# Seven block products instead of eight in the 512-token feed-forward blocks

## What was changed

The 512-column blocks are computed as 2 x 2 block products with seven products instead of eight (the Strassen-Winograd scheme). The columns are split into latent and context (256 each), the inner dimension into two halves, and the output rows into a and b (up), or two neighbouring output tiles (down). Each product has 256 columns, four tiles deep for up. The width of g is treated in two halves of 12 and 10 tiles (`HALVES`): up chunks of the first half, then four down chunks over that half (two output tiles each, products six tiles deep), then the same for the second half (five deep). SP's bytes stay the same.

VectorE forms three of the weight operands and replaces a fourth's slot in the ring by a sum (`weight_sums`, four operations of 512 columns for up, 768 or 640 for down, one chunk ahead), forms the sums of the moving operands (`moving_sums`, once per block for h with 1024 columns, once per pair of tiles for g with 256), and combines the seven results. ScalarE copies the first product (M1) to SBUF and applies the Silu to the two halves of a in place. The order on TensorE is M1, M2, M6, M5, M7, M3, M4, all through the rotating eight banks; M6 waits for the weight sums. In the first chunk M1 and M2 wait for single tiles of h, M6 for the sums of h.

The loops are unrolled on all engines. The last block, 256 columns wide, keeps its products (`ffn_narrow`, unrolled). The adaLN dots go to three blocks: in (0, 0) two and one tile a chunk by turns for up and three for each down chunk, in (0, 1) one and two, in (1, 0) one and one or two; 57, 38 and 33 tiles. Bias, gains and gates move to the turns between up and down, and for the third norm to the start of the mixer. `norm` (0, 0) and (0, 2) form the first chunk's weight sums ahead of the reciprocal on VectorE. Buffers in `R` are laid out anew.

```diff
+HALVES = (12, 10)
+DOWNS = [n * 256 for n in HALVES]
...
+ADA = {(0, 0): ([2, 1] * 11, [3] * 8), (0, 1): ([1] * FT, [2] * 8), (1, 0): ([1] * FT, [2, 1, 1, 1, 2, 1, 1, 2])}
...
+            def seven(c, key, nk, left, right, ready):
+                sums = w_sum[c % 2][:, 0:3 * nk * P].rearrange("p (s k n) -> p s k n", s=3, k=nk)
+                products = (("M1", left[0], right["11"]), ("M2", left[1], right["21"]), ("M6", sums[:, 0], right["T2"]),
+                            ("M5", left[2], right["T1"]), ("M7", sums[:, 1], right["T3"]),
+                            ("M3", sums[:, 2], right["22"]), ("M4", left[3], right["T4"]))
+                for name, weight, moving in products:
+                    if name == "M6":
+                        w_summed.wait(pe, c)
+                    b = bank(key + (name,))
+                    for k in range(nk):
+                        ready(name, k)
+                        last = mm(ps[b][:, 0:S], weight[:, k, :], moving[k], start=k == 0, stop=k == nk - 1)
+                    last.then_inc(ps_full[b], 1)
+                used(c, key + ("M4",))
...
+                lo, hi = hT[:, 0:n, :], hT[:, n:DT, :]
+                right = {"11": [lo[:, k, 0:S] for k in range(n)], "21": [hi[:, k, 0:S] for k in range(n)],
+                         "22": [hi[:, k, S:T] for k in range(n)], "T3": [lo[:, k, S:T] for k in range(n)],
+                         "T1": [h_sum[:, 0, k, :] for k in range(n)], "T2": [h_sum[:, 1, k, :] for k in range(n)],
+                         "T4": [h_sum[:, 2, k, :] for k in range(n)]}
+                for hf in range(2):
+                    for j in range(HALVES[hf]):
+                        def h_is_ready(name, k):
+                            if (hf, j) == (0, 0):
+                                if name in ("M1", "M2"):
+                                    h_ready.wait(pe, (l, w, k if name == "M1" else n + k))
+                                elif name == "M6" and k == 0:
+                                    h_sums.wait(pe, (l, f))
+                        c = chunk_at[l, ("up", f, hf)] + j
+                        wt = weights(c)[:, 0:UP_CHUNK].rearrange("p (q k n) -> p q k n", q=4, k=n)
+                        seven(c, ("up", l, f, hf, j), n, [wt[:, i] for i in range(4)], right, h_is_ready)
...
+                    for j in range(DT // 2):
+                        def g_is_ready(name, k):
+                            if j == 0:
+                                if name in ("M1", "M2"):
+                                    g_lat.wait(pe, (l, f, hf, 2 * k + (name == "M2")))
+                                elif name == "M6":
+                                    g_sums.wait(pe, (l, f, hf, k))
+                        c = chunk_at[l, ("down", f, hf)] + j
+                        wt = weights(c)[:, 0:DOWNS[hf]].rearrange("p (q k n) -> p q k n", q=4, k=m)
+                        seven(c, ("down", l, f, hf, j), m, [wt[:, i] for i in range(4)], g_right, g_is_ready)
...
+            def load_ada(at, n):
+                g = sum(ada_loads) % 2
+                if ada_loads[g]:
+                    sp.wait_ge(ada_used[g], ada_loads[g])
+                sp.dma_start(ada_buf[g][:, 0:n, :], dram["ada"][at:at + n, :, :].rearrange("n p d -> p n d"))\
+                    .then_inc(ada_landed[g], 16)
+                ada_loads[g] += 1
+                return at + n
...
+                        for hf in range(2):
+                            for j in range(HALVES[hf]):
+                                if (l, f, hf) != (0, 1, 0) or j > 1:
+                                    load(chunk_at[l, ("up", f, hf)] + j)
+                                at = load_ada(at, up_tiles.pop(0))
+                            for j in range(DT // 2):
+                                load(chunk_at[l, ("down", f, hf)] + j)
+                                at = load_ada(at, down_tiles.pop(0))
...
+                earlier = [None, None]
+                for hf in range(2):
+                    for kind, n in (("up", HALVES[hf]), ("down", DT // 2)):
+                        for j in range(n):
+                            s, key = (chunk_at[l, (kind, f, hf)] + j) % 2, (kind, l, f, hf, j)
+                            src = full(act, key + ("M1",))
+                            if earlier[s]:
+                                act.wait_ge(*freed(earlier[s] + ("M6",)))
+                            do(A(part[s][:, 0, :], src[:, 0:S], ACT.Copy), freed(key + ("M1",)))
+                            earlier[s] = key
+                            if kind == "up":
+                                act.wait_ge(*freed(key + ("M2",)))
+                                do(A(pre[s][:, 0:S], pre[s][:, 0:S], ACT.Silu), activated.of((l, f, hf, j, 0)))
+                                act.wait_ge(*freed(key + ("M3",)))
+                                do(A(pre[s][:, S:T], pre[s][:, S:T], ACT.Silu), activated.of((l, f, hf, j, 1)))
...
+                if (l, w) in ((0, 0), (0, 2)):
+                    weight_sums(chunk_at[l, ("up", w // 2, 0)])
...
+            def weight_sums(c):
+                l, key, _ = order[c]
+                nk = DT // 2 if key[0] == "up" else HALVES[key[2]] // 2
+                dve.wait_ge(landed[c % 2], 16 * (c // 2 + 1))
+                q = ring[:, c % 2, 0:4 * nk * P].rearrange("p (q n) -> p q n", q=4)
+                s = w_sum[c % 2][:, 0:3 * nk * P].rearrange("p (s n) -> p s n", s=3)
+                do(tt(s[:, 1, :], q[:, 0, :], q[:, 2, :], ALU.subtract))
+                then(tt(q[:, 2, :], q[:, 2, :], q[:, 3, :], ALU.add))
+                then(tt(s[:, 0, :], q[:, 2, :], q[:, 0, :], ALU.subtract))
+                do(tt(s[:, 2, :], q[:, 1, :], s[:, 0, :], ALU.subtract), w_summed.of(c))
+            def moving_sums(b11, b12, b21, b22, t1, t2, t4, event):
+                do(tt(t1, b12, b11, ALU.subtract))
+                then(tt(b12, b22, b12, ALU.subtract))
+                then(tt(t2, b22, t1, ALU.subtract))
+                do(tt(t4, b21, t2, ALU.subtract), event)
...
+                do.settle()
+                h_ready.wait(dve, (l, 2 * f, DT - 1))
+                moving_sums(hT[:, 0:n, 0:S], hT[:, 0:n, S:T], hT[:, n:DT, 0:S], hT[:, n:DT, S:T],
+                            h_sum[:, 0], h_sum[:, 1], h_sum[:, 2], h_sums.of((l, f)))
+                up_tiles, down_tiles = (list(n) for n in ADA[l, f])
+                at = FIRST + sum(map(ada_count, FAST[:FAST.index((l, f))]))
+                for hf in range(2):
+                    for j in range(HALVES[hf]):
+                        c = chunk_at[l, ("up", f, hf)] + j
+                        s, key = c % 2, ("up", l, f, hf, j)
+                        s1, u2, u3 = part[s][:, 0, :], part[s][:, 1, :], part[s][:, 2, :]
+                        src = full(dve, key + ("M2",))
+                        dve.wait_ge(*freed(key + ("M1",)))
+                        do(tt(pre[s][:, 0:S], src[:, 0:S], s1, ALU.add), freed(key + ("M2",)))
+                        weight_sums(c + 1)
+                        src = full(dve, key + ("M6",))
+                        then(tt(u2, src[:, 0:S], s1, ALU.add), freed(key + ("M6",)))
+                        m5 = full(dve, key + ("M5",))
+                        do(tt(pre[s][:, S:T], m5[:, 0:S], u2, ALU.add))
+                        src = full(dve, key + ("M7",))
+                        then(tt(u3, src[:, 0:S], u2, ALU.add), freed(key + ("M7",)))
+                        do(tt(b_ctx[s], m5[:, 0:S], u3, ALU.add), freed(key + ("M5",)))
+                        at = ada_group(l, f, at, up_tiles.pop(0))
+                        src = full(dve, key + ("M3",))
+                        do(tt(pre[s][:, S:T], src[:, 0:S], pre[s][:, S:T], ALU.add), freed(key + ("M3",)))
+                        src = full(dve, key + ("M4",))
+                        then(tt(u3, src[:, 0:S], u3, ALU.add), freed(key + ("M4",)))
+                        activated.wait(dve, (l, f, hf, j, 0))
+                        do(tt(g_s[:, j, 0:S], u3, pre[s][:, 0:S], ALU.mult), g_lat.of((l, f, hf, j)))
+                        activated.wait(dve, (l, f, hf, j, 1))
+                        do(tt(g_s[:, j, S:T], b_ctx[s], pre[s][:, S:T], ALU.mult))
+                        if j % 2:
+                            do.settle()
+                            p = j // 2
+                            moving_sums(g_s[:, j - 1, 0:S], g_s[:, j - 1, S:T], g_s[:, j, 0:S], g_s[:, j, S:T],
+                                        g_sum[:, p, 0, :], g_sum[:, p, 1, :], g_sum[:, p, 2, :], g_sums.of((l, f, hf, p)))
...
+                        c = chunk_at[l, ("down", f, hf)] + j
+                        s, key = c % 2, ("down", l, f, hf, j)
+                        s1, u2, u3 = part[s][:, 0, :], part[s][:, 1, :], part[s][:, 2, :]
+                        g0, g1 = gate_s[:, l, 2 * f, 2 * j, :], gate_s[:, l, 2 * f, 2 * j + 1, :]
+                        x0l, x0c = xT[:, 2 * j, 0:S], xT[:, 2 * j, S:T]
+                        x1l, x1c = xT[:, 2 * j + 1, 0:S], xT[:, 2 * j + 1, S:T]
```

(22 more changed lines are left out.)

328 lines of the change are left out of this document (172 added, 156 removed).

## The computation

```python
def adaln(x, g, shift, scale):
    return rmsnorm(x, g) * (1 + scale) + shift

def swiglu(h, w13, w2):                      # w13: 1024 x 5632, w2: 2816 x 1024
    a, b = jnp.split(h @ w13, 2, axis=-1)
    return (jax.nn.silu(a) * b) @ w2

def half_ffn(y, m, idx, norm, w13, w2):
    return y + 0.5 * m[idx + 2] * swiglu(adaln(y, norm, m[idx], m[idx + 1]), w13, w2)
...
    mod = jnp.split((jax.nn.silu(c) @ p['ada_w'] + p['ada_b'])[:, None, :], N_MOD, axis=-1)
    mod_c = jnp.split((jax.nn.silu(c_ctx) @ p['ada_w'] + p['ada_b'])[None, None, :], N_MOD, axis=-1)
    x = half_ffn(x, mod, 0, p['ffn1_norm'], p['ffn1_w13'], p['ffn1_w2'])
    xc = half_ffn(xc, mod_c, 0, p['ffn1_norm'], p['ffn1_w13'], p['ffn1_w2'])
```

## Baseline

| | us |
|---|---|
| median of 3 runs | 3273.93 |
| lowest and highest run | 3269.82 and 3276.47 |
| profiled execution, first to last instruction | 3273.4 |
| first up pass to last down pass, three 512-token blocks | 457.4, 457.8, 456.6 |
| mean granted TensorE clock, share of 2.4 GHz | 0.939 |

### One profiled run, no edit

How to read it: one execution, slowest core, us unless ns; L and a number is a source line. 1 busy time by engine, 2 the same in 40 slices (tenths; PEclk the granted TensorE clock), 3 DMA queues, 4 the chain that set the end, 5 groups by cost and what they waited for, 6 DMA issues and landing times.

```text
span 3273.4 us, 22679 instructions
## 1 busy us (share of the span) xinstructions
PE 2990.8 (91%) x8784; PEld 1620.4 (50%) x8784; DVE 1096.0 (33%) x1952; ACT 473.7 (14%) x757; POOL 0.2 (0%) x4
## 2 busy tenths in 40 slices
PE   4999998999696799989999989999989867699999
PEld 1444443545462344434444434444437635288788
DVE  6444302177656501125555010000023744511100
ACT  2000001133213300010000010000012321210210
POOL 0000000000000000000000000000000000000000
PEclk6999999999787799999999999999999977699999
DMA  5444321211100022124554112222112210034343
GB/s 222 170 171 172 121 83 52 77 65 36 68 1 19 1 77 77 64 103 173 192 192 175 70 56 77 77 77 83 70 52 103 74 68 0 20 116 142 128 158 137
DMA packets 49711, 312.64 MB, mean 96 GB/s; under 512 B 4336, under 2 KB 5360, under 8 KB 24944
## 3 DMA queue, kind: packets, MB, share of 16 engines
q1 hardware_dynamic: 49648, 311.78, 26.7%
HBM read 310.72 MB, written 1.05 MB: 95 GB/s over the span
## 4 chain that ended last, share of the span: by engine, by line
PE 86%; DVE 10%; issue 2%; ACT 2%; DMA 0%; SPq 0%; DVEq 0%; ACTq 0%
PE ps L342 33%; PE ps L361 16%; PE ps L374 8%; PE ps L636 8%; PE ps L640 4%; PE ps L649 3%; DVE R L1292 2%; PE ps L407 2%; PE ps L532 1%; PE ps L521 1%; DVE R L995 1%; PE ps L493 1%; PE ps L389 1%; PE ps L322 1%; PE ps L600 1%
## 5 line engine op out<-in xcount | busy, mean ns | idle before, releaser
L342 PE MATMUL ps<-hT,ring 128*128 128x512 f32 (+1 forms) x2816 | 1068.5, 543 | 49.8 <-DVE hT L1037 42.6
L342 PEld LDWEIGHTS ps<-hT,ring 128*128 128x128 f32 x2816 | 539.1, 192 | 579.2 <-issue 560.3
L361 PE MATMUL ps<-R,ring 128*128 128x512 f32 (+1 forms) x1408 | 530.2, 539 | 5.1 <-DVE R L1059 5.1
L361 PEld LDWEIGHTS ps<-R,ring 128*128 128x128 f32 x1408 | 267.2, 190 | 268.2 <-issue 259.1
L374 PE MATMUL ps<-hT,ring 128*128 128x512 f32 (+1 forms) x960 | 350.3, 524 | 23.9 <-issue 23.9
L995 DVE CUSTOM_DVE_ANT_0 R<-R 128x1024 f32<-128x1024 f32 x288 | 333.7, 1220 | 5.5 <-DMA R<-in_ada 5.3
L1059 DVE TENSOR_TENSOR R<-R,ps 128x512 f32 (+1 forms) x88 | 54.7, 622 | 740.6 <-PE ps L342 740.6
L374 PEld LDWEIGHTS ps<-hT,ring 128*128 128x128 f32 x960 | 184.8, 195 | 176.2 <-issue 166.8
L636 PE MATMUL ps<-hT,ring 128*128 128x512 f32 (+1 forms) x768 | 255.7, 486 | 0.7 <-ACT R L802 0.7
L1045 DVE SCALAR_TENSOR_TENSOR xT<-ps,gate_s,xT 128x256 f32<-128x256 f32 x80 | 35.8, 481 | 548.5 <-PE ps L361 474.7
L802 ACT ACTIVATE R<-ps 128x512 f32<-128x512 f32 (+2 forms) x200 | 96.3, 495 | 709.4 <-PE ps L636 342.1
(11 more groups left out here) (169 smaller groups left out, 1840.5 us busy)
## 6 DMA issues: line engine op xcount, KB each, us to landing
ring<-in_up SPq DMA_DIRECT2D x88, 1024.0 KB, 4.7
R<-in_ada SPq DMA_DIRECT2D x35, 1536.0 KB, 6.4
ring<-in_down SPq DMA_DIRECT2D x32, 1408.0 KB, 5.9
ring<-in_merge SPq DMA_DIRECT2D x24, 1536.0 KB, 6.5
ring<-in_proj SPq DMA_DIRECT2D x34, 1024.0 KB, 4.7
R<-in_ada SPq DMA_DIRECT2D x11, 1024.0 KB, 4.8
R<-in_ada SPq DMA_DIRECT2D x4, 2048.0 KB, 17.3
ring<-in_wout SPq DMA_DIRECT2D x8, 1024.0 KB, 4.7
```

Of the source, the lines that this page charges most:

```text
L342: last = mm(ps[b][:, 0:W], wt[:, ab, k, :], hT[:, k, 0:W], start=k == 0, stop=k == DT - 1)
L361: last = mm(ps[b][:, 0:W], wt[:, k, :], g_ff[:, k, 0:W], start=k == 0, stop=k == FT - 1)
```

## Expected

TensorE's up and down feed-forward products were taken to bound the kernel. From 3273.4 us, minus 163.3 in the three 512-token blocks, plus 2.7 in norm (0, 0), minus 1 in the last block: 3111.8, forecast 3112, range 3102 to 3140.

## On the chip

Change in run time: -5.0%.

The changed kernel takes 3111.35 us, the median of four runs (3100.0 to 3115.04), against 3271.88 us before in the same comparison (3269.42 to 3276.47). The ratio is 0.9503, 95% interval 0.9483 to 0.9522. The forecast was 3112 us, within 3102 to 3140. The profiled execution spans 3112.5 us, 160.9 less than the 3273.4 of before.

A forecast was written before the change was run, and what follows sets the result against it.

The forecast's parts named there:

- Passes: In the three 512-token blocks, 1848 passes of 256 columns at 0.2158 us each, 398.8 us a block.
- Rival (4): In the blocks, small groups cost more, so seven products cost as much as eight; kernel 3294 us; chance 0.01.
- The start: At each 512-token block's start, M6 waits 4.9 us for four sums of h; TensorE idles 5 to 6 us.
- The restart: At each 512-token block's start, the clock falls while TensorE idles; 2.6 us counted, bounds 0 and 2.6.
- Rival (2): At the blocks' starts, the first two products keep the clock up, no second restart; 3104 us; chance 0.10.
- the early products: First two products of a block's first chunk: 16 passes, 6.9 us at low clock, ending by about 62, off the path.
- VectorE: Under an up chunk of 12.1 us, VectorE works 10.4 us in (0, 0), 9.3 in the others; it stays hidden.
- The lag doesn't grow: In the last down chunks of (0, 0), VectorE is full, 15.1 of 15.1 us, but falls no further behind.
- Loads: Weights land in the two-slot ring after 4.7 us for 1 MB, 5.9 for 1.4 MB; VectorE idles 1 to 2 us.
- Rival (3): Loads landing later than about 13 us into a chunk cost one for one, making the kernel slower; chance 0.03.
- Turns: From up to down, cover of about 2 us; zero charged, a longer VectorE lag costs one for one, six times.
- The rest: Last block, only unrolled, 1 us less; first chunk's weight sums in norm (0, 0) plus 2.7 us; ScalarE not pressed.

The follow-up runs named there:

- Experiment 8: Changed kernel with 12 products of a constant, 128 columns, between M2 and M6 in each 512-token block's first chunk: 3108.8 us, ratio 0.9504.
- experiment 1: Changed kernel with the first of the seven products, M1, issued twice, 792 more passes: 3262.6 us, ratio 0.9971.
- experiment 2: Changed kernel with product M3 taking only its first tile, 612 passes fewer: 2975.8 us.
- experiment 3: Changed kernel with two more VectorE operations of 512 columns in each up chunk: 3115.9 us.
- experiment 4: Changed kernel with five more VectorE operations of 512 columns in each up chunk: 3194.6 us, ratio 0.976.
- 5: Changed kernel with the adaLN dots in two blocks, as in the kernel before: 3162.1 us, ratio 0.966.
- experiment 7: Changed kernel with the next chunk's feed-forward weights issued only when M7 of the current chunk is complete: 3328.4 us, ratio 1.017.
- experiment 6: Changed kernel with the next chunk's feed-forward weights issued only when M6 of the current chunk is complete: 3153.7 us, ratio 0.964.

## Looking back

### Why the prediction was right, point by point

**Passes.** 1848 passes of 256 columns at 0.2158 us: right. Experiment 8 shows 0.2160 in the blocks, experiment 1 0.2167 for added ones, experiment 2 takes them away at the same price. Rival (4), that seven small products cost as much as eight, is out: eight cost 166 us more. Head and blocks together gained 54.0 + 55.0 + 54.8 = 163.8 us, where 51.9 + 55.0 + 53.8 = 160.7 were forecast.

**The start.** Right in mechanism, with two terms off. The four sums delay M6 as worked out. The restart costs 1.5, 2.4 and 1.5 us, measured against experiment 8, not 2.6 each time. The forecast took its price from one start of before, and those differ as well: the same 704 passes took 304.78, 305.09 and 303.90 us. Rival (2), no restart, is out for this kernel, and experiment 8 shows what it would have been. But the argument against it was thin. By the forecast's own terms the early products end at 55.12 + 0.6 + 6.9 = 62.6, not "about 62", which leaves 4.8 us of idle against the 4.6 us after which the clock had fallen before. They took 5.67 us and left 5.54 in (0, 0); in (0, 1) they left 4.58 us, and the clock fell all the same. That it fell three times is in part luck. The sums of chunk 0 in norm (0, 0) take 2.7 us as forecast, but the first operation on hT moved by 56.06 - 54.39 = 1.7 only: the head ahead of it became 1.0 us shorter. 0.6 of that is the first load of adaLN tiles, after which VectorE's dots began at 12.80 instead of 13.42 us.

**VectorE.** 10.3 and 9.0 us a chunk against 10.4 and 9.3: right. It stays hidden with two operations more (experiment 3, 11.5 us a chunk measured) and no longer where 12.6 us and more were worked out (4 and 5). "The lag doesn't grow" held for the last down chunks of (0, 0): VectorE was done 3.6 us after the last pass, the figure of the forecast, and the statistics covered it. The Trainium skill, page "VectorE: DVE Perf Modes", section "The TRN2 errata — SBUF-src ops pay a fixed extra latency per instruction", says that many small operations each pay a fixed cost; the trace agrees in the single operation and shows how much: 0.42 us for 256 columns, less where the next is issued without a wait. By the rule in full a chunk would have been 11.5 us, and the measured one is 10.3.

**Loads.** The landing was hidden, 1.1 us of VectorE's time and none of TensorE's. Rival (3) was right as a mechanism that can make this kernel slower than before (experiment 7), and wrong in its point: it put 13 us into a chunk, by the wait for the sums. The wait that comes first is M1's for the landing itself, at 12.1 us.

**Turns.** No cost, as charged; cover of about 2 us, as worked out: a landing 5 us later makes TensorE wait 3.5 us (experiment 6). What I had not seen is that the turns also end every lag: in experiments 4 and 5 what VectorE owes is collected at each of the six, so its excess counts nearly in full (58 us of waits in experiment 4, where 41 + 2 x 12 = 65 were worked out before the credit).

**The rest.** The last block gained 1.6 us against 1, by another way than forecast: 1.1 us of it is a wait of TensorE for g (L1059) at the turn from up to down, which is gone. Its up products take 154.94 us unrolled and took 154.80 in the loop, so the loop cost nothing that these rows show. The Trainium skill, page "Runtime: NRT & Kernel Launch", section "Instruction fetch mechanics", holds that a taken branch stalls the fetch if its target isn't among the instructions at hand, and that this favours unrolling. The trace doesn't show such a gain for this loop, and no run here shows whether its target was at hand. The mixers took 4.5 us more, which no term of mine held. Without them the kernel would be under its forecast by as much, so part of the agreement in the total is luck; the agreement block by block is not. The four runs themselves lie between 3100.0 and 3115.04 us, so a miss of a few us in the total would not have told anything either.

### What to carry to other kernels

Where one engine runs without a gap, count its instructions at the price of the same shape elsewhere in the trace, and spend the care on the turns: which wait asks for everything that a hidden engine still owes. Cover is as long as the nearest such turn allows, not as the busy shares say. Before a start that waits for sums, put first the products that need none.
